# Modulation in groups of four panels: quadrants that hold four panels at one row block instead of one panel at four row blocks

### What is the reference?

```python
def modulate(x, c, norm_g, w_mod, b_mod):
    mod = jax.nn.silu(c) @ w_mod + b_mod
    shift, scale, gate = jnp.split(mod, 3, axis=-1)
    h = rms_norm(x, norm_g) * (1 + scale[:, None, :]) + shift[:, None, :]
    return h, gate[:, None, :]

def trunk(...):
    for l in range(DEPTH):            # DEPTH = 2
        h, gate = modulate(x, c, norm_g[l], w_mod[l], b_mod[l])
        # layer 0: gMLP (4 heads) and retention (8 heads); layer 1: gated linear attention (8 heads)
        y, S = mixer(h, ...)
        x = x + gate * y
    return rms_norm(x, final_g), ...
```

### What does the change do?

The first 8 panels stay as they are. The other 16 become four groups of four neighbouring panels: gates of layer 0, shift of layer 1, scale of layer 1, gates of layer 1. A batch is now one row block of four panels (two loads of 128 x 1024 values, in rows of 4 KB), and each quarter of the bank `T[0]` sums one panel over all 16 row blocks in place. There are as many batches as before (64), of four matmuls each, at the same places between granules. For shift and scale, ScalarE copies the bank once per group and TensorE turns it with four 128 x 128 transposes into `T[1]`. For gates, VectorE adds the bias to the bank directly and GpSimd stores the four quarters with four DMAs; no copy and no `select`. The bias is loaded with four DMAs per gate group. Since `T[0]` is held by a group, the gMLP heads' turned outputs go to other banks.

```diff
-N_MOD = 24
-PANEL = [(0, q // 2 + 4 * (q % 2)) for q in range(8)] + [
-    (0, 8), (1, 0), (1, 1), (0, 9), (0, 10), (0, 11), (1, 8), (1, 9),
-    (1, 2), (1, 3), (1, 4), (1, 5), (1, 6), (1, 7), (1, 10), (1, 11)]
-GATES = [q for q in range(N_MOD) if PANEL[q][1] >= 8]
-IN_HEAD = [[[], [8], [9, 10]], [[11], [12], [13]], [[16], [17], [18]], [[19], [20], [21]]]
-IN_OUT = [[14, 15], [22, 23]]
-BATCH = {}
-for q in range(N_MOD):
-    for b in range(NBATCH):
-        BATCH[q, b] = NBATCH * q + b
-        if q in (9, 10):
-            BATCH[q, b] = NBATCH * 9 + 2 * b + q - 9
+N_FIRST, N_GROUP, N_SEL = 8, 4, 12
+PANEL = [q // 2 + 4 * (q % 2) for q in range(N_FIRST)]
+G_GATE = (0, 3)
+GROUP = [(0, 8), (1, 0), (1, 4), (1, 8)]
+N_BATCH = NBATCH * N_FIRST + KT * N_GROUP
+IN_HEAD = [[0, 4, 8], [4, 4, 4], [4, 4, 4], [4, 4, 4]]
+PLACE = {}
 BEHIND = {n: [] for n in range(N_GM)}
-for h in range(A_HEADS):
-    for p in range(3):
-        for q in IN_HEAD[h][p]:
-            for b in range(NBATCH):
-                g = 2 * b + 1 if len(IN_HEAD[h][p]) > 1 else 4 * (b // 2) + 3
-                BEHIND[(h // 2) * (N_GM // 2) + 24 * (h % 2) + 8 * p + g + 2].append((q, b))
 for ph in range(2):
-    for i in range(8):
-        BEHIND[min(ph * (N_GM // 2) + 48 + 4 * (i // 2) + 5, N_GM - 1)].append((IN_OUT[ph][i // 4], i % 4))
-SLOT = [nb % 5 if nb < 8 * NBATCH else 1 + nb % 2 for nb in range(N_MOD * NBATCH)]
-TURN = [SLOT[:nb].count(SLOT[nb]) for nb in range(N_MOD * NBATCH)]
-LAST = [max([-1] + [n for n in range(nb) if SLOT[n] == SLOT[nb]]) for nb in range(N_MOD * NBATCH)]
+    for h in (2 * ph, 2 * ph + 1):
+        for p in range(3):
+            for g in ((), (3, 7), (1, 3, 5, 7))[IN_HEAD[h][p] // 4]:
+                nb = NBATCH * N_FIRST + 2 * len(PLACE)
+                PLACE["head", h, p, g] = (nb, nb + 1)
+                BEHIND[ph * (N_GM // 2) + 24 * (h % 2) + 8 * p + g + 2] += [nb, nb + 1]
+    for pn in range(4):
+        nb = NBATCH * N_FIRST + 2 * len(PLACE)
+        PLACE["out", ph, pn] = (nb, nb + 1)
+        BEHIND[min(ph * (N_GM // 2) + 48 + 4 * pn + 5, N_GM - 1)] += [nb, nb + 1]
+SLOT = [nb % 5 if nb < NBATCH * N_FIRST else 1 + nb % 2 for nb in range(N_BATCH)]
+TURN = [SLOT[:nb].count(SLOT[nb]) for nb in range(N_BATCH)]
+LAST = [max([-1] + [n for n in range(nb) if SLOT[n] == SLOT[nb]]) for nb in range(N_BATCH)]
...
+            if kind == "gm":
+                return (T[1], SC, OB[0], OB[1])[q] if wide else OB[q % 2]
             return (T[0], T[1], OB[0], OB[1])[q] if wide else T[q % 2]
...
-                for q, b in BEHIND[n]:
-                    load_batch(q, b)
+                for nb in BEHIND[n]:
+                    load_group(nb)
 
...
+            def load_group(nb):
+
+                i, k = group_of(nb)
+                layer, p = GROUP[i]
+                sp.wait_ge(s["mod_used"], LAST[nb] + 1)
+                for q in range(2):
+                    c0 = (p + 2 * q) * W
+                    sp.dma_start(MT[SLOT[nb]][q], w_m[layer][:, k, c0:c0 + 2 * W].rearrange("p (j n) -> p j n", j=2))\
                         .then_inc(mod_in[SLOT[nb]], 16)
...
-            def gate_bias(i):
-
-                if i < len(GATES):
-                    layer, p = PANEL[GATES[i]]
-                    if i:
-                        pool.wait_ge(s["gate_out"], 16 * i)
-                    pool.dma_start(gb[0:NC9, :], b_m[layer, p * W:p * W + W].partition_broadcast(NC9))\
+            def gate_bias(n):
+
+                layer, p = GROUP[G_GATE[n]]
+                if n:
+                    pool.wait_ge(s["gate_out"], 64 * n)
+                for j in range(4):
+                    pool.dma_start(gb[32 * j:32 * j + 32, :], b_m[layer, (p + j) * W:(p + j) * W + W].partition_broadcast(32))\
                         .then_inc(s["gb_in"], 16)
 
-            def gate_store(q):
-
-                if q in GATES:
-                    layer, p = PANEL[q]
-                    pool.wait_ge(s["sel_done"], q + 1)
-                    pool.dma_start(gate_dram[layer, :, (p - 8) * W:(p - 7) * W], gb[0:NC9, :])\
+            def gate_store(n):
+
+                layer, _ = GROUP[G_GATE[n]]
+                pool.wait_ge(s["sel_done"], N_FIRST + G_GATE[n] + 1)
+                for j in range(4):
+                    pool.dma_start(gate_dram[layer, :, j * W:j * W + W], gb[32 * j:32 * j + NC9, :])\
                         .then_inc(s["gate_out"], 16)
-                    gate_bias(GATES.index(q) + 1)
+                if n == 0:
+                    gate_bias(1)
...
+            def group_out(i):
+
+                act.wait_ge(s["mod_used"], group_end(i))
+                act.wait_ge(s["sel_full"], N_FIRST + i - 1)
+                act.activation(modsb, T[0][:, :], ACT.Copy).then_inc(s["modsb_done"], 1)
...
-                    for q in IN_HEAD[h][p]:
-                        panel_out(q)
+                    if (h, p) == (3, 0):
+                        group_out(2)
...
-                if pn % 2:
-                    panel_out(IN_OUT[ph][pn // 2])
+                if (ph, pn) == (0, 3):
+                    group_out(1)
...
-                if p >= 8:
-                    i = GATES.index(q)
-                    dve.wait_ge(s["gb_in"], 16 * i + 16)
-                    dve.tensor_tensor(gb[0:NC9, :], src[0:NC9, :], gb[0:NC9, :], ALU.add).then_inc(s["sel_done"], 1)
-                    return
...
+            def group_vec(c):
+                return vecT[:, c:c + 16].rearrange("p (j c o) -> p j c o", j=4, o=1).to_broadcast([P, 4, 4, NC9])
+
+            def group_turned(i):
+
+                layer, p = GROUP[i]
+                dve.wait_ge(s["sel_full"], N_FIRST + i)
+                m = modT[:, 4 * p:4 * p + 16, :].rearrange("p (j c) n -> p j c n", j=4)
+                src = T[1][:, :].rearrange("p (c j n) -> p j c n", c=4, j=4)[:, :, :, 0:NC9]
+                last = dve.tensor_tensor(m, src, group_vec(48 * layer + 4 * p), ALU.add)
+                if p:
+                    dve.drain()
+                    last = dve.scalar_tensor_tensor(out=m, in0=m, scalar=1.0, in1=group_vec(96 + KT * layer),
+                                                    op0=ALU.add, op1=ALU.mult)
+                last.then_inc(s["sel_done"], 1)
+
+            def gates_biased(n):
+
+                dve.wait_ge(s["mod_used"], group_end(G_GATE[n]))
+                dve.wait_ge(s["gb_in"], 64 * n + 64)
+                dve.tensor_tensor(gb, T[0][:, :], gb, ALU.add).then_inc(s["sel_done"], 1)
 
...
-                        if g < len(before_panels(h, p)):
-                            selected(before_panels(h, p)[g], SC)
+                        if (h, p, g) == (1, 1, 2):
+                            gates_biased(0)
+                        if (h, p, g) in ((2, 0, 1), (3, 1, 2)):
+                            group_turned(h - 1)
...
+            def group_batch(nb):
+
+                i, k = group_of(nb)
+                if k == 0:
+                    if i == 1:
+                        pe.wait_ge(s["sel_done"], N_FIRST + 1)
+                    else:
+                        pe.wait_ge(s["modsb_done"], N_FIRST + (0, 0, 1, 2)[i])
+                pe.wait_ge(mod_in[SLOT[nb]], 32 * TURN[nb] + 32)
+                for j in range(4):
+                    ins = mm(T[0][32 * j:32 * j + CROW, :], cT[:, k, :], MT[SLOT[nb]][j // 2][:, j % 2, :],
+                             k == 0, k == KT - 1)
+                ins.then_inc(s["mod_used"], 1)
+
+            def turn_group(i):
+
+                pe.wait_ge(s["modsb_done"], N_FIRST + i)
+                pe.wait_ge(s["sel_done"], N_FIRST + i)
+                for c in range(4):
+                    ins = pe.transpose(T[1][:, P * c:P * c + P], modsb[:, P * c:P * c + P], ident[:, :])
+                ins.then_inc(s["sel_full"], 1)
+
             def select(q, dst):
 
                 pe.wait_ge(s["modsb_done"], q + 1)
                 at_least(pe, s["sel_done"], q)
-                if PANEL[q][1] >= 8:
-                    ins = mm(dst[0:NC9, :], sel[:, :], modsb)
-                else:
-                    for c in range(4):
-                        ins = mm(dst[:, NC9 * c:NC9 * c + NC9], modsb[:, P * c:P * c + P], sel[:, :])
+                for c in range(4):
+                    ins = mm(dst[:, NC9 * c:NC9 * c + NC9], modsb[:, P * c:P * c + P], sel[:, :])
                 ins.then_inc(s["sel_full"], 1)
 
...
-                        if g < len(before_panels(h, p)):
-                            select(before_panels(h, p)[g], SC)
+                        if (h, p, g) in ((2, 0, 1), (3, 1, 1)):
+                            turn_group(h - 1)
                         if p == 2 and g == 3:
                             mix()
                         if before and p == 0 and g in (3, 4):
                             turn_out(before, 2 * (g - 3))
                         if before and p == 0 and g == 5:
                             turned(before)
-                        for q, b in batches_in_head(h, p, g):
-                            batch(q, b)
```

(116 more changed lines are left out.)

### What did one profiled run look like?

One profiled execution on the slowest core, in us unless ns is written; L12 is line 12 of the kernel. 1 busy time (PEld: TensorE's weight loads), 2 busy tenths in 40 slices (PEclk: granted clock), 3 DMA queues, 4 the chain that ended last, 5 costly groups with the idle time before them and its releaser, 6 DMA issues.

```text
span 2745.0 us, 36717 instructions
## 1 busy us (share of the span) xinstructions
PE 2689.4 (98%) x13329; PEld 2064.7 (75%) x13329; DVE 1281.3 (47%) x1864; ACT 888.1 (32%) x1255; POOL 522.9 (19%) x622
## 2 busy tenths in 40 slices
PE   6999999999999999999999999999999999999998
PEld 3667777777788888888877777787868777787866
DVE  2334343334345445355555463544645463544656
ACT  1423222222223332233323534422434334422431
POOL 2201130002211013111123120231112120231113
PEclk8999999999999999999999999999999999999999
DMA  9867676666744456455544364555455464655454
GB/s 380 314 246 245 217 242 228 220 217 228 231 143 156 158 178 195 139 177 172 171 151 139 101 218 148 202 161 183 155 186 191 123 218 150 201 160 185 154 190 154
DMA packets 297093, 523.44 MB, mean 191 GB/s; under 512 B 26649, under 2 KB 125097, under 8 KB 296425
## 3 DMA queue, kind: packets, MB, share of 16 engines
q1 hardware_dynamic: 256882, 389.17, 43.0%
q0 software_dynamic: 40064, 132.31, 14.1%
HBM read 460.40 MB, written 60.96 MB: 190 GB/s over the span
## 4 chain that ended last, share of the span: by engine, by line
PE 91%; issue 3%; DVE 2%; DMA 2%; POOL 1%; ACT 1%; DVEq 0%; POOLq 0%; SPq 0%; ACTq 0%
PE acc L1706 76%; PE turn L1706 5%; PE scores L1706 4%; PE mixed L1706 4%; DMA state<-in_w_mod 1%; POOL work L576 1%; DMA work<-in_w_mod 1%; PE turn L1854 1%; DVE state L1658 1%; POOL small L540 0%; POOL out L670 0%; DVE work L1649 0%; PE turn L2103 0%; PE turn L2016 0%; DMA out<-state 0%
## 5 line engine op out<-in xcount | busy, mean ns | idle before, releaser
L1706 PE MATMUL acc<-whi,hT_hi 128*128 128x512 f32 x2496 | 989.0, 396 | 4.4 <-POOL hT_lo L723 1.8
L1706 PE MATMUL acc<-whi,hT_lo 128*128 128x512 f32 x2496 | 973.1, 390 | 0.0
L1706 PE MATMUL acc<-wlo,hT_hi 128*128 128x512 f32 x2496 | 972.9, 390 | 0.0
L1130 DVE TENSOR_TENSOR wlo<-raw,whi 128x1024 fp32r<-128x1024 f32 x413 | 523.9, 1276 | 604.2 <-ACT whi L783 603.8
L783 ACT ACTIVATE whi<-raw 128x1024 fp32r<-128x1024 f32 x413 | 435.8, 1059 | 919.4 <-PE acc L1706 910.5
L1706 PEld LDWEIGHTS acc<-whi,hT_hi 128*128 128x128 f32 x2496 | 468.7, 188 | 155.8 <-issue 54.8
L1706 PEld LDWEIGHTS acc<-whi,hT_lo 128*128 128x128 f32 x2496 | 468.8, 188 | 100.4
L1706 PEld LDWEIGHTS acc<-wlo,hT_hi 128*128 128x128 f32 x2496 | 469.3, 188 | 92.6
L1706 PE MATMUL acc<-whi,yT_hi 128*128 128x512 f32 x768 | 302.2, 394 | 7.2 <-DVE work L1374 3.8
L1141 DVE TENSOR_TENSOR wlo<-raw,whi 128x1024 fp32r<-128x1024 f32 x131 | 165.6, 1266 | 300.9 <-ACT whi L797 300.0
L1706 PE MATMUL acc<-wlo,yT_hi 128*128 128x512 f32 x768 | 299.8, 390 | 0.0
(11 more groups left out here) (246 smaller groups left out, 1822.3 us busy)
## 6 DMA issues: line engine op xcount, KB each, us to landing
raw<-in_w_in_o SPq DMA_DIRECT2D x384, 256.0 KB, 3.2
state<-in_w_mod SPq DMA_DIRECT2D x154, 512.0 KB, 5.6
raw<-in_w_in_e SPq DMA_DIRECT2D x256, 256.0 KB, 3.0
raw<-in_w_in_e SPq DMA_DIRECT2D x96, 512.0 KB, 6.6
out<-state POOLq DMA_DIRECT2D x96, 512.0 KB, 3.9
state<-in_state_gla POOLq DMA_DIRECT2D x64, 512.0 KB, 5.7
raw<-in_w_out_o SPq DMA_DIRECT2D x128, 256.0 KB, 3.5
raw<-in_w_out_e SPq DMA_DIRECT2D x32, 512.0 KB, 6.7
```

What stands on the lines that cost most here:

```text
L1130: dve.tensor_tensor(wlo[jj][:, :, :], raw[jj][:, :, :], whi[jj][:, :, :].bitcast(F32), ALU.subtract).then_inc(s["lo_ready"], 1)
L1706: return pe.matmul(out, lhsT, rhs, start=start, stop=stop, skip_group_check=True)
```

### How fast was the old version?

| what | value |
|---|---|
| median of three runs | 2748.13 us |
| span of the profiled execution | 2745.0 us |
| the profiled execution's engines, busy: TensorE matmul | 2689.4 us (98%) |
| TensorE weight load | 2064.7 us (75%) |
| VectorE | 1281.3 us (47%) |
| ScalarE | 888.1 us (32%) |
| GpSimd | 522.9 us (19%) |
| TensorE share of the chain that ended last | 91% (issue 3%, VectorE 2%, DMA 2%) |
| window 200 to 300 us: TensorE busy, granted clock, DMA share | 100.00 us, 1.00, 0.72 |
| window 600 to 700 us: TensorE busy, granted clock, DMA share | 99.34 us, 1.00, 0.65 |

### Did it help?

Run time went down by 0.5%.

The changed kernel takes 2735.07 us, the median of four runs (2733.85 to 2735.41); the kernel before took 2747.86 us on the same chip (four runs). The ratio is 0.995 with a 95% interval of 0.9938 to 0.9962, so 12.8 us are gone, far more than the runs scatter.

A forecast was written before the change was run, and what follows sets the result against it. The prediction took TensorE to bound the kernel past the first stage. Some 16 us of selects leave and about 1.5 us of transposes come in, net 14.5 us less, giving 2733.6 us, between 2729 and 2740.

The forecast's parts named there:

- TensorE bounds the stretch, and what leaves its queue leaves the time: Where the 16 later panels are made: TensorE is busy 99 to 100 of every 100 us and works in order.
- The selects are worth 16 us: Small matmuls of 16 later panels leave TensorE: 0.81 us per shift or scale panel, some 0.1 us more than 1.04 per gate.
- The eight transposes cost 1.5 us with their interruptions: Shift and scale groups: 2 x 4 transposes join TensorE's stream at 0.14 us each, 1.1 us, about 1.5 with two interruptions.
- The larger bias load at the start is harmless: Kernel start: the three extra bias loads lie on GpSimd's queue, which waits there anyway, so they should stay hidden.
- The hand-overs stay hidden: Bank T[0], bias add by VectorE and copy by ScalarE: one or more granules, 4 us each, pass before TensorE needs them.
- the strongest way to the other side: Late row-block loads or the held bank: TensorE waits about 0.7 us at 32 batch pairs, 22 us; about 2756 us.
- Twelve copies of ScalarE go, without worth: Later panels: twelve ScalarE copies and VectorE's waits for selects go, with no gain in time.
- Sum: Whole kernel: 14.5 us less on TensorE, the rest hidden, giving 2733.6 us.

### Why was the prediction nearly right?

The main cause of the gain is that sixteen steps left TensorE's in-order stream, which has next to no gaps in this stretch: the selects, small matmuls that added up the four partial sums of each of the 16 later panels. With matmuls of the same number and shape put back at the same places, and nothing else, the changed kernel went from 2734.9 to 2752.6 us, and the part of TensorE's stream that holds them from 544.7 to 561.8 us. The gain does not come from the sums in place or from the loads in longer rows (the batches' matmuls were busy for 77.9 us before and 78.6 us after), nor from the hand-overs between engines that fell away, for which TensorE did not wait before.

- *TensorE bounds the stretch, and what leaves its queue leaves the time.* Right. From the last granule ahead of the later panels to the second of retention (granules 16 to 129) the stream takes 544.7 instead of 559.1 us, 14.4 us less.
- *The selects are worth 16 us.* Nearly: 17.0 us. A gate panel was put at 1.14 us and gave 1.18. A shift or scale panel was put at 0.81 us and gave 0.95: the interval behind the select, which is 0.13 us longer than the others, was left out of its price. Eight of each at these prices are 15.6 us, which the prediction rounded up to 16.
- *The eight transposes cost 1.5 us with their interruptions.* They cost 0.98 us; four of them overlap and lengthen the stream by 0.49 us. The net on TensorE was therefore 16.0 us and not 14.5.
- *The larger bias load at the start is harmless, since it lies on GpSimd's queue, which waits there anyway.* Wrong, and one of the two steps that failed. The queue had room, but the DMA engines had not: their share is above 1 until 60 us. The load grew from 18 to 256 KB, as the bias now goes to 128 partitions instead of nine. The load of the first granule's weights was issued at 33.1 us with the bias moved behind the first stage, at 34.0 us with 18 KB, at 35.1 to 36.1 us with 256 KB (four executions) and at 37.6 us twice with 768 KB; the first granule started at 53.7 us, 54.25 us, 54.8 to 56.8 us, and 57.0 and 58.0 us. So the bias does delay the start. What that is worth in the whole time is less sure. In the two traces compared the first stage is 2.0 us longer, 0.5 us by the late start and most of the rest by a granule at half clock. But such stretches come and go: granule 16 started at 166.1, 166.2, 169.4 and 169.8 us with 256 KB, at 166.6 us with the bias moved, at 167.3 and 169.7 us with 768 KB. The medians of the changed kernel lie in the order of the load, 2732.9 us without it at the start, 2734.9 us with it and 2737.5 us with it tripled, with intervals that overlap; clear of the scatter, though barely, is only the kernel before, which took 2751.9 instead of 2748.3 us when given 768 KB.
- *The hand-overs stay hidden, and the strongest way to the other side is a wait of 0.7 us at each pair of batches.* The hand-overs of the bank did stay hidden, and no batch waited: from 165 to 735 us TensorE waits for 2.7 us in all, 1.3 us of it as before. But the other 1.4 us are a wait that came from where none was looked for, the second step that failed. With the gate store gone, the next panel's gate rows are fetched some 6.6 us earlier relative to the weights of retention, and delay them; TensorE waits 1.3 to 2.1 us for VectorE in five executions. With the fetch delayed by 7 us this wait was 0.7 us, and then the gate rows came last. That the collision is the whole cause is not shown; that it is a part of it is.
- *Twelve copies of ScalarE go, without worth.* Fourteen went (16 later panels were copied once each, two groups are now), and they were without worth.
- *Sum.* In the two traces compared, 17.0 - 1.0 - 2.0 - 1.4 = 12.6 us, beside 12.7 us of the spans and 12.8 us of the medians. The forecast of 14.5 us was 1.7 us too high: 1.5 us too little on TensorE, and 3.4 us of side effects priced at nothing. It named 2733.6 us with a range of 2729 to 2740 us, which holds the 2735.07 us; that it came so near is in part luck, as the two errors partly cancelled.

### What carries over to other kernels?

Where one engine works in order and without gaps, price what leaves its queue by the distance between the starts around it, the longer interval behind it included, and not by the busy time of the instruction alone. Then ask of each load that becomes larger or is issued earlier which burst it now falls into: GpSimd's queue had time for the bias and for the gate rows, but the DMA engines were full or nearly so (a share above 1 in the first stage, 0.91 to 1.02 from 690 to 702 us). In the traces compared the two places lost 3.4 us of the 16.0 us, though not all of it is shown to come from these loads. A round trip that is removed may have kept two bursts apart.

### What did the runs show that was not expected?

- 238 KB more in a stretch where the DMA engines were full came with a first granule that started 0.5 to 2.5 us later, and at the 404 to 410 GB/s of the windows they would take only 0.6 us by themselves. The Trainium skill ("DMA: Bandwidth & Descriptors", section "Where 436 GB/s comes from") puts the bound for loads from HBM at about 358 GB/s of a core and that of the fabric at about 435 GB/s; the windows of this trace hold 404 to 410 GB/s, above the first and below the second, and the measurement decides.
- TensorE's granted clock falls to one half (1.2 GHz) for single stretches, in the first stage behind short waits, and not in the same places in each execution: the first granule took 4.33 us before, 5.95 us after, 4.36 us with the selects put back and 5.97 us in the kernel before with 768 KB of bias. One such stretch is worth 1.6 us, which is as much as most of the effects at the start that were to be measured. Far behind, one granule at about 1427 us took 5.8 us at half clock in both executions of the changed kernel and 4.2 us in the execution with the bias moved, which made a run with nothing changed at that place 1.6 us shorter.
